# One orientation of the inverse in the delta solver, and value products of attention in rounded parts

## The diff under test

The solver keeps one orientation of the inverse in PSUM. The mask step writes it twice, with the mask and with the transposed mask, from masks stored as bfloat16; TensorE transposes the masked copy beside the first product, ScalarE copies both results out together, and one product instead of two grows the inverse. The zero products that opened the PSUM banks and ScalarE's copies of the start values into PSUM go. In attention the weights and values are split into rounded parts, the value products work on two tiles of queries at once, VectorE computes the low parts, and GpSimd normalises.

```diff
-        a_pt = [at("a_pt0", 147, [NCH, SEQ]), at("a_pt1", 159, [NCH, SEQ])]
+        pt_hi = at("pt_hi", 147, [2, NCH, 2 * P], F32R)
+        pt_lo = at("pt_lo", 159, [2, NCH, 2 * P], F32R)
...
+        def pt_parts(i, dst):
+            b, t = i // 2 % 2, i % 2
+            for c in (0, 3):
+                yield dst[:, b, c:c + 3, P * t:P * t + P], ps[:, c // 3, 0:384].rearrange("p (c n) -> p c n", c=3)
...
 # GpSimd
+            for i in range(4 * H):
+                g.wait_ge(s("at_rc"), i + 1)
+                g.tensor_scalar(a_p[:, i % 2, :], a_p[:, i % 2, :], a_m[:, 2, i % 4:i % 4 + 1], None, ALU.mult)\
+                 .then_inc(s("at_pn"), 1)
...
 # ScalarE
             def evac_pt(i):
                 a.wait_ge(s("at_tr"), i + 1)
-                t = i % 4
-                a.activation(a_pt[i // 4 % 2][:, :, P * t:P * t + P].rearrange("p (b c) n -> p b c n", b=2),
-                             ps[:, 0:2, 0:384].rearrange("p b (c n) -> p b c n", c=3), ACT.Copy)\
-                 .then_inc(s("at_pt"), 1)
+                for dst, src in pt_parts(i, pt_hi):
+                    a.activation(dst, src, ACT.Copy).then_inc(s("at_pt"), 1)
...
-                if i >= 4 and t == 2:
-                    out_head(i // 4 - 1)
+                if i >= 8 and t == 0:
+                    out_head(i // 4 - 2)
...
-                a.wait_ge(s("t_open"), h + 1)
-                for gr in range(3):
-                    a.wait_ge(s("t_set"), h * 3 + gr + 1)
-                    a.activation(ps[:, TRB[gr], 0:2 * P], d_q[:, 1, 2 * gr:2 * gr + 2].rearrange("p c n -> p (c n)"),
-                                 ACT.Copy).then_inc(s("t_ps"), 1)
...
-                    a.activation(d_q[:, 0, 2 * (i % 3):2 * (i % 3) + 2].rearrange("p c n -> p (c n)"), ps[:, 2 + i % 2, 0:2 * P],
-                                 ACT.Copy).then_inc(s("sv_qc"), 1)
+                    a.activation(d_qu[:, i % 2].rearrange("p c n -> p (c n)"), ps[:, 2 + i % 2, :], ACT.Copy).then_inc(s("sv_qc"), 1)
...
 # VectorE
-                v.wait_ge(s("at_rc"), i + 1)
-                v.tensor_scalar(a_p[:, i % 2, :], a_p[:, i % 2, :], a_m[:, 2, t:t + 1], None, ALU.mult)\
-                 .then_inc(s("at_pn"), 1)
+            def low_pt(i):
+                for n, ((dst, src), (hi, _)) in enumerate(zip(pt_parts(i, pt_lo), pt_parts(i, pt_hi))):
+                    v.wait_ge(s("at_pt"), 2 * i + n + 1)
+                    v.tensor_tensor(dst, src, hi.bitcast(F32), ALU.subtract).then_inc(s("at_pl"), 1)
...
                 if i:
-                    normalise(i - 1)
-            normalise(4 * H - 1)
+                    inverse_sum(i - 1)
+                if i >= 2:
+                    low_pt(i - 2)
...
-                    v.tensor_tensor(d_w[:, gr], ps[:, TRB[gr], :].rearrange("p (c n) -> p c n", c=4),
-                                    tri_mask[:, lv - 1, :].unsqueeze(1).to_broadcast([P, 4, P]), ALU.mult).then_inc(s("sv_w"), 1)
+                    v.tensor_tensor(d_w[:, gr].rearrange("p (m c) n -> p m c n", m=2),
+                                    ps[:, TRB[gr], 0:2 * P].rearrange("p (c n) -> p c n", c=2).unsqueeze(1).to_broadcast([P, 2, 2, P]),
+                                    tri_pair[:, lv - 1].unsqueeze(2).to_broadcast([P, 2, 2, P]), ALU.mult).then_inc(s("sv_w"), 1)
...
 # TensorE, attention
-                for c in range(NCH):
-                    last = mm(ps[:, 2 + n % 2, P * t:P * t + P], a_v[:, c, n // 4], a_pt[n % 2][:, c, P * t:P * t + P],
-                              c == 0, c == NCH - 1)
+                for c in range(3 * part, 3 * part + 3):
+                    for x, (vv, pp) in enumerate(((v_hi, pt_hi), (v_hi, pt_lo), (v_lo, pt_hi))):
+                        last = mm(half, vv[:, c, n // 4], pp[:, j % 2, c], c == 0 and x == 0, c == NCH - 1 and x == 2)
...
+            def transposes(i):
+                pe.wait_ge(s("at_pn"), i + 1)
+                for c in range(NCH):
+                    if i and c % 3 == 0:
+                        pe.wait_ge(s("at_pl"), 2 * (i - 1) + c // 3 + 1)
+                    last = pe.transpose(ps[:, c // 3, P * (c % 3):P * (c % 3) + P], a_p[:, i % 2, P * c:P * c + P], ident)
+                last.then_inc(s("at_tr"), 1)
...
-            for i in range(4 * H):
+            for i in range(4 * H + 3):
                 if i + 2 < 4 * H:
                     scores(i + 2)
...
+                if i >= 3:
+                    weigh((i - 3) // 2, (i - 3) % 2)
+                if i < 4 * H:
+                    transposes(i)
...
 # TensorE, delta head
-                pe.wait_ge(s("d_l"), h + 1)
-                pe.wait_ge(s("d_tokc"), h * 2 + 1)
-                for gr in range(3):
-                    last = mm(ps[:, TRB[gr], 0:2 * P], zeros[:], no_tri[:].rearrange("p d n -> p (d n)"))
-                last.then_inc(s("t_open"), 1)
...
                 for gr in range(3):
-                    tr = ps[:, TRB[gr], :]
-                    pe.wait_ge(s("t_ps"), h * 3 + gr + 1)
-                    for i in range(2):
-                        last = pe.matmul(tr[:, P * (2 + i):P * (3 + i)], d_q[:, 1, 2 * gr + i], ident, start=False, stop=True,
+                    pe.wait_ge(s("t_set"), h * 3 + gr + 1)
+                    for k in range(2):
+                        last = pe.matmul(ps[:, TRB[gr], P * k:P * k + P], d_x[:, 2 * gr + k], ident, start=k == 0, stop=True,
                                          is_transpose=True, skip_group_check=True)
...
                     for k in range(2):
-                        last = mm(ps[:, 2 + i % 2, P * k:P * k + P], d_s[lv % 2][:, 2 * gr + k], d_w[:, gr, 2 + k])
+                        mm(ps[:, 2 + i % 2, P * k:P * k + P], d_s[lv % 2][:, 2 * gr + k], d_w[:, gr, 2 + k])
+                    for k in range(2):
+                        last = pe.transpose(ps[:, 2 + i % 2, P * (2 + k):P * (3 + k)], d_w[:, gr, k], ident)
                     last.then_inc(s("sv_q"), 1)
...
                     for k in range(2):
-                        q_, w_ = d_q[:, 0, 2 * gr + k], d_w[:, gr, k]
-                        last = add(ps[:, TRB[gr], P * (2 + k):P * (3 + k)], w_, q_)
-                        if lv < LEVELS - 1:
-                            last = add(ps[:, TRB[gr], P * k:P * k + P], q_, w_)
+                        last = add(ps[:, TRB[gr], P * k:P * k + P], d_qu[:, i % 2, 2 + k], d_qu[:, i % 2, k])
```

More of the change, by code:

```diff
@@ L117, in build @@
         masks = cb[:, 0:14 * P].rearrange("p (d l m) -> p d l m", d=2, l=LEVELS)
-        off_mask, tri_mask = masks[:, 0], masks[:, 1]
+        off_mask = masks[:, 0]
+        tri_pair = cb[:, LEVELS * P:(2 * LEVELS - 1) * P].bitcast(BF16).rearrange("p (l m n) -> p l m n", m=2, n=P)
         rope_c = cb[:, 14 * P:14 * P + SEQ]
@@ L148, in build @@
         a_kc = at("a_kc", 204, [HKV, CTX])
-        a_v = at("a_v", 187, [NCH, HKV, P])
+        v_hi = at("v_hi", 186.5, [NCH, HKV, P], F32R)
+        v_lo = at("v_lo", 192.5, [NCH, HKV, P], F32R)
         i_raw = [at(f"i_raw{i}", 147 + 16 * i, [T]) for i in range(2)]
@@ L172, in build @@
         d_t = at("d_t", 138, [2, NCH, P])
-        d_r = at("d_r", 144, [2, NCH, P])
-        d_q = at("d_q", 150, [2, NCH, P])
+        d_r = at("d_r", 144, [2, NC_X, P])
+        d_qu = at("d_qu", 148, [2, 4, P])
+        d_x = at("d_x", 153, [NCH, P])
         d_s = [at(f"d_s{i}", 156 + 3 * i, [NCH, P]) for i in range(2)]
@@ L193, in build @@
         hn = at("hn", 207.5, [NG])
-        zeros = at("zeros", 206.75, [P], BF16)
         no_tri = at("no_tri", 207, [2, P], BF16)
@@ L361, in _ @@
             g.wait_ge(s("cb_loaded"), 16)
+            for i in range(4 * H):
+                g.wait_ge(s("at_rc"), i + 1)
+                g.tensor_scalar(a_p[:, i % 2, :], a_p[:, i % 2, :], a_m[:, 2, i % 4:i % 4 + 1], None, ALU.mult)\
+                 .then_inc(s("at_pn"), 1)
             g.wait_ge(s("o_at"), H + 1)
             g.memset(d_up[:], 0.0).then_inc(s("d_up0"), 1)
-            g.memset(zeros[:], 0.0)
-            g.tensor_scalar(no_tri[:], tri2, -1.0, -30000.0, ALU.add, ALU.mult).then_inc(s("zeros"), 1)
+            g.tensor_scalar(no_tri[:], tri2, -1.0, -30000.0, ALU.add, ALU.mult).then_inc(s("no_tri"), 1)
             def bc(x):
@@ L625, in _ @@
                 a.wait_ge(s("at_vt"), j + 1)
-                a.activation(a_v[:, :, j, :].rearrange("p (b c) n -> p b c n", b=2),
+                a.activation(v_hi[:, :, j, :].rearrange("p (b c) n -> p b c n", b=2),
                              ps[:, 2 * j:2 * j + 2, 0:384].rearrange("p b (c n) -> p b c n", c=3), ACT.Copy).then_inc(s("at_vc"), 1)
@@ L648, in _ @@
                     evac_pt(i - 1)
-                if i >= 4 and t == 2:
-                    out_head(i // 4 - 1)
+                if i >= 8 and t == 0:
+                    out_head(i // 4 - 2)
             evac_pt(4 * H - 1)
+            out_head(H - 2)
             out_head(H - 1)
@@ L678, in decay_out @@
                 a.wait_ge(s("d_mn"), h * 4 + (2 * d + 2))
```

(83 more changed lines are left out.)

## The computation

```python
def _delta_rule(q, k, v, beta, g, s0):
    ...
    l_mat = jnp.where(strict, jnp.einsum('nbhid,nbhjd->nbhij', kb, kc) * decay, 0.0)
    rhs = jnp.concatenate([vc * bc[..., None], kb * jnp.exp(gcum)[..., None]], axis=-1)
    sol = lax.linalg.triangular_solve(l_mat, rhs, left_side=True, lower=True, unit_diagonal=True)
    ...

def _attend(q, k, v):
    ...
    s = jnp.einsum('bqkgd,bskd->bkgqs', qg, k).astype(jnp.float32) * (ATTN_DH ** -0.5)
    p = jax.nn.softmax(s, axis=-1).astype(v.dtype)
    o = jnp.einsum('bkgqs,bskd->bqkgd', p, v)
    return o.reshape(b, lq, ATTN_Q)
```

## Where the time went without the edit

| | |
|---|---|
| time, median of 3 runs | 2089.89 us (2088.38 to 2100.05) |
| span of the profiled execution | 2087.0 us |
| TensorE busy | 1997.5 us (96%) |
| VectorE busy | 1146.0 us (55%) |
| ScalarE busy | 796.8 us (38%) |
| GpSimd busy | 225.5 us (11%) |
| the chain that ended last | PE 84%; issue 5%; DVE 5%; ACT 4%; POOL 1%; DMA 1% |

### Profiler output for the unedited kernel

The page is one execution under the profiler, slowest core; times in us unless marked ns, Lnnn a source line. Parts: engine busy times, 40 slices in busy tenths (PEclk is TensorE's granted clock), DMA queues, the critical chain, the costliest instruction groups (busy, mean ns, idle before and its releaser), DMA issues.

```text
span 2087.0 us, 31213 instructions
## 1 busy us (share of the span) xinstructions
PE 1997.5 (96%) x11289; PEld 1710.1 (82%) x11289; DVE 1146.0 (55%) x2095; ACT 796.8 (38%) x1289; POOL 225.5 (11%) x211
## 2 busy tenths in 40 slices
PE   7899999999996999999999999999999979999996
PEld 3788888888884779888888888898888858888885
DVE  6677655555446655476676667666533353233335
ACT  4322222111226655465456536544422352223122
POOL 0000000000000210041242144133000000000000
PEclk9999999999998999999999999999999989999998
DMA  8233333333221430011011001100222313222322
GB/s 310 81 121 121 121 121 121 122 124 127 80 81 54 131 92 1 11 46 46 30 45 45 34 31 45 45 28 23 71 100 92 139 41 102 100 98 93 101 91 80
DMA packets 49036, 174.74 MB, mean 84 GB/s; under 512 B 6724, under 2 KB 6852, under 8 KB 48720
## 3 DMA queue, kind: packets, MB, share of 16 engines
q1 hardware_dynamic: 37632, 129.95, 18.4%
q0 software_dynamic: 11344, 43.97, 6.3%
HBM read 167.03 MB, written 4.24 MB: 82 GB/s over the span
## 4 chain that ended last, share of the span: by engine, by line
PE 84%; issue 5%; DVE 5%; ACT 4%; POOL 1%; DMA 1%; SPq 0%; ACTq 0%; DVEq 0%; POOLq 0%
PE ps L1413 77%; PE ps L1417 4%; PE ps L1666 1%; DVE d_w L1269 1%; DMA w_first<-WMOD 1%; ACT w_hi L422 1%; DVE X L908 1%; DVE n_y L900 1%; PE ps L1795 1%; POOL d_s L381 1%; DVE m_part L1009 1%; ACT n_t L486 0%; DVE w_lo L826 0%; ACT L713 0%; ACT L708 0%
## 5 line engine op out<-in xcount | busy, mean ns | idle before, releaser
L1413 PE MATMUL ps<-h_hi,w_hi 128*128 128x512 f32 (+1 forms) x1712 | 548.2, 369 | 19.9 <-DVE h_lo L883 10.9
L422 ACT ACTIVATE w_hi<-raw 128x1024 fp32r<-128x1024 f32 x221 | 233.9, 1058 | 797.5 <-PE ps L1413 792.5
L1413 PE MATMUL ps<-h_lo,w_hi 128*128 128x512 f32 (+1 forms) x1712 | 537.1, 361 | 0.0
L1413 PE MATMUL ps<-h_hi,w_lo 128*128 128x512 f32 (+1 forms) x1712 | 529.2, 359 | 0.0
L826 DVE TENSOR_TENSOR w_lo<-raw,w_hi 128x1024 fp32r<-128x1024 f32 x221 | 272.1, 1232 | 422.9 <-ACT w_hi L422 422.8
L1413 PEld LDWEIGHTS ps<-h_hi,w_hi 128*128 128x128 f32 x1712 | 319.3, 190 | 75.5 <-issue 22.9
L1413 PEld LDWEIGHTS ps<-h_lo,w_hi 128*128 128x128 f32 x1712 | 324.2, 190 | 49.4 <-issue 3.4
L1413 PEld LDWEIGHTS ps<-h_hi,w_lo 128*128 128x128 f32 x1712 | 324.2, 189 | 49.0
L1413 PE MATMUL ps<-g_hi,w_hi 128*128 128x512 f32 (+1 forms) x528 | 158.4, 355 | 0.0
L1413 PE MATMUL ps<-g_hi,w_lo 128*128 128x512 f32 (+1 forms) x528 | 157.9, 353 | 0.0
L1413 PE MATMUL ps<-g_lo,w_hi 128*128 128x512 f32 (+1 forms) x528 | 157.8, 353 | 0.0
(11 more groups left out here) (270 smaller groups left out, 2692.5 us busy)
## 6 DMA issues: line engine op xcount, KB each, us to landing
raw<-W SPq DMA_DIRECT2D x221, 512.0 KB, 3.4
w_mod<-WMOD POOLq DMA_DIRECT2D x56, 512.0 KB, 3.7
w_mod<-WMOD SPq DMA_DIRECT2D x12, 512.0 KB, 15.4
g_row<-g_rows POOLq DMA_DIRECT2D x8, 768.0 KB, 6.0
X<-XT SPq DMA_DIRECT2D x4, 768.0 KB, 7.2
a_sw<-i_n POOLq DMA_DIRECT2D x40, 64.0 KB, 1.9
w_first<-WMOD SPq DMA_DIRECT2D x4, 512.0 KB, 12.8
x_spill<-X POOLq DMA_DIRECT2D x1, 2048.0 KB, 8.1
```

The source lines that it names most:

```text
L422: a.activation(w_hi[:, b.pair], raw[:, b.raw], ACT.Copy).then_inc(s("w_hi"), 1)
L1413: return pe.matmul(out, lhsT, rhs, start=start, stop=stop)
```

## Expected

The prediction took TensorE to bound both attention and solver. Attention 5, solver 12 and opening 10 us summed to 27 us off 2090, so 2063 us, 8 times in 10 between 2044 and 2082 us.

## Timing with the edit

New time over old: 0.9956, so close to no change.

The changed kernel takes 2083.11 us (median of 9 runs, 2077.16 to 2089.17). Against the kernel before on the same chips the ratio is 0.9956, 95% interval 0.9938 to 0.9974: about 9 us faster, or 0.4% (the two medians lie 6.8 us apart). The forecast was 2063 us.

What follows compares the result with a forecast made beforehand.

Steps and rivals of the forecast that it cites:

- Attention: Attention's value products: 0.3 us less on each of 32 tiles, 9.6 us at most; counted as 5 us faster.
- the forecast's product count: Attention: 18 rounded products per two tiles replace 6 float32 products a tile, 1.04 us a tile instead of 1.34.
- strongest way to slower: Attention's chain at 3.7 us a tile costs 21 us, solver steps give nothing: 2101 us; slower by over 0.5%: 0.07.
- Solver: Delta heads' solver: 24 TensorE records fewer, 2.7 us a head at most; counted as 1.5 us a head, 12 us.
- Opening: Start of each delta head: zero products, 0.93 us wait and 0.24 us issue go; about 1.2 us a head, 9.6 us.

## Afterwards

### Why the prediction was wrong

The forecast was 2063 us, range 2044 to 2082; 2083.1 was measured. The direction was right, with a third of the size, and the change of 0.4% fell where the forecast had put a chance of 0.13 (within 0.5%). The sum had three terms.

**Attention, forecast 5 us faster, measured 3.8 us slower (the step that failed most).** The step said that TensorE's pace, 2.75 us a tile in place of 3.04, would hold, and that GpSimd merely joins the chain. I had put no time on GpSimd's normalisation. It takes 2.2 us where VectorE took 0.62, and it closes a loop over two tiles: transposes 0.85, ScalarE's copy 0.87 (its second half beside the next link), VectorE's low parts 1.02, the next maximum 0.95, reciprocal 0.15, normalisation 2.21, transposes again: 5.9 us, so 2.97 us a tile. TensorE gains 0.07 us a tile and not 0.3. Against the 2.3 us that this gives in the body stand the longer ends: VectorE's two low parts of the values (0.96 us each) come ahead of the first maximum, and in the fill TensorE waits for GpSimd and its granted clock is 0.57 from 780 to 785 us, after 5 us in which TensorE was busy for 2.96, while before it was back at 1.00 by 776 us. The first transposes come 2.8 us later after the values' own, and some 3.4 us more go before the pace is reached and in the last tiles. With the normalisation cut to a sixth of its columns the pace was 2.78 us and the stretch 8.9 us shorter than in the changed kernel, 5.1 us shorter than before: the forecast's product count was right, its chain was not, and 8.9 us is about all that lies between 5 us gained and 3.8 us lost. With attention's code as before and the delta heads as changed, the kernel took 2079.9 us.

The forecast did name this loop as its strongest way to slower, but at 3.7 us a tile, guessed, and with 21 us of loss. The loop came, at 2.97 us; it was left out of the sum.

**Solver (the growth of the inverse), forecast 1.5 us a head, measured 0.15 us in some heads and 1.8 us in others, 5.2 us for all eight where 12 were forecast.** The step said that 24 matmul records fewer are worth 2.7 us a head and that VectorE's side work, the decay tables of the next head, takes 1.2 us of it back. The count was right: steps of 1.11 us for 1.34. The term that was mis-sized is the loss: I took VectorE's side work to be as long as its rows. The 0.23 us that TensorE gives up in each step was slack in which VectorE did that work, and the work's length is not its own. Where it meets an instruction of GpSimd, one of the two waits for the other. A minimum of 0.55 us takes 1.88 us when GpSimd's product goes first; such heads took 71.85 us (slow), the others 70.20 (fast), and 73.4 before. The records start within 0.01 us of each other in both kinds, GpSimd's first each time, so what decides it is not in the trace. With one wait added on GpSimd, so that VectorE always comes first, all heads took 70.4 us and the median fell by 7 us (2076.1 us). With the width cut to 128 columns the instructions still took 1.2 and 1.4 us, the heads 70.6 us and the kernel 2074.5. With the six decay instructions of VectorE left out, heads took 68.96 us and the solver was 3.05 us shorter than before. The wait itself is not new: in the kernel before the same minimum took 1.46 us in all seven heads. But the same width cut gained only 0.5 us a head there, which fits that TensorE's 12 records a step covered most of it.

The Trainium skill's "SBUF — State Buffer", section "Who interferes with whom", states that VectorE, in its two-port modes or with two inputs in SBUF, and GpSimd hold one pair of ports as an exclusive lock for a whole instruction, that the second fully blocks, and that "issue order, not op shape, decides who blocks". The trace agrees with the lock: 0.55 and 1.89 us one way, 1.88 and 1.46 us the other, and 0.55 us in all heads once GpSimd was made to come second. The mask, whose one input is in PSUM, took 0.69 us in both.

**Opening, forecast 1.2 us a head, measured 1.41 in seven heads and 0.4 in the last.** The step said that the three zero products at the start of each head and the wait ahead of them go. The wait of 0.93 us for the copied keys and the products are gone. Put back alone, they cost 12.7 us (2095.9 us), and the kernel was no longer faster than before.

The cause of the measured outcome: some 10 us of the gain are the opening, some 5 us are all that the solver gave, and attention took 4 us back. 10 + 5 - 4 = 11 us by the traces; the runs give 9 us. GpSimd's slow normalisation and VectorE's waits for GpSimd took the rest of the forecast.

### What to carry to other kernels

When work moves to an engine that has been idle, look for how long that engine takes for this very form and size, and walk the loop that it closes, over as many tiles as there are buffers; the idle share says nothing. When a change takes work from the bounding engine in a loop where VectorE and GpSimd both run, what comes next is the wait between these two, and the order of the two can be worth as much as the width of either (heads of 70.4 us with the order fixed, 70.6 with the width cut to a sixth or a quarter). A wait that holds up the bounding engine once in each head is small in every table, and here it was most of the gain.

### What the hardware showed that I had not expected

- GpSimd multiplied 768 float32 columns by one scalar a partition in 2.205 us and 128 columns in 0.604 us; a product of two tensors of 768 columns, one of them repeated along the columns, took it 1.47 us at its shortest. The form with one tensor is the slower one.
- Two instructions that start 0.01 us apart on VectorE and GpSimd end in two ways, 1.6 us a head apart, from one head to the next of the same execution. GpSimd's record started first in every one of these heads.
- At a granted clock of 1.00, the same stream of products took 554.8 us in six profiled executions and 564.8 us in three; nothing here shows why.
